# A decoder layer on one core: the vector constants moved to the other DMA queue, and wider idle products in two waits of TensorE

## The edit

The small tile `vec` (128 partitions x 101 numbers) is loaded from the sync engine's queue, behind its two pieces of x and ahead of the weights, and no longer from ScalarE's queue, where it lay ahead of the constants `ca`. Three idle products of 272 columns follow the sum of squares and one follows the spreading. In the wait for the top four, the four idle products of 128 columns behind the first bias products give way to one of 256 columns ahead of them and one behind; these read `xn2`, so a wait for it is added.

```diff
@@ block.sync
             for c in (0, 2):
                 spe.dma_start(xT[:, 2 * c:2 * c + 2, :], xT_in[:, 2 * c:2 * c + 2, :]).then_inc(xT_in_s[c], 16)
+            spe.dma_start(vec[:, :], vec_in[:, :]).then_inc(vec_in_s, 16)
             for n, (kind, a, w) in enumerate(LOADS):
@@ block.tensor
+            def keep_clock_long(bank, cols, n):
+
+                for _ in range(n):
+                    nc.tensor.matmul(ps[:, bank, 0:cols.shape[1]], ones, cols, start=True, stop=True)
+
...
             ins.then_inc(xsum_done, 1)
+            keep_clock_long(2, xsq[:, 0, :], 3)
             pe.wait_ge(rstd_ready, 1)
             for q in range(4):
                 ins = nc.tensor.matmul(ps[:, 3 + q, 0:Q], spread[32 * q:32 * q + 32, :], rx_std[32 * q:32 * q + 32, :],
                                        start=True, stop=True)
             ins.then_inc(rstd_done, 1)
+            keep_clock_long(2, xsq[:, 0, :], 1)
...
             pe.wait_ge(sel0_ready, 1)
             pe.wait_ge(logits_read, 1)
+            pe.wait_ge(xn2_ready, 1)
+            keep_clock_long(7, xn2[:, 0, 0:256], 1)
             up_bias(0)
-            keep_clock(7, 4)
+            keep_clock_long(7, xn2[:, 0, 0:256], 1)
             pe.wait_ge(mask_ready, 1)
@@ block.scalar
             for c in (1, 3):
                 act.dma_start(xT[:, 2 * c:2 * c + 2, :], xT_in[:, 2 * c:2 * c + 2, :]).then_inc(xT_in_s[c], 16)
-            act.dma_start(vec[:, :], vec_in[:, :]).then_inc(vec_in_s, 16)
             act.dma_start(ca[:, P:], ca_in[:, P:]).then_inc(const_in, 16)
```

## The program it belongs to

```python
h = concatenate([meta, x])                      # 272 x 1024
xn = rms_norm(h, norm_mix_g)
proj = xn @ w_in                                # split among attention, recurrence and gates
attn = mla_branch(proj[...], ...)               # 8 heads, causal, low-rank queries and keys
rec = rglru_branch(proj[...], ...)              # convolution of 4, gated linear recurrence
h = h + (sigmoid(g_a) * attn + sigmoid(g_r) * rec) @ w_out
h = h + moe_ffn(rms_norm(h, norm_ffn_g), ...)   # 32 experts, 1024 -> 2 x 1024 -> 1024, top 4
out = rms_norm(h, norm_final_g)[16:]

def moe_ffn(xt, ...):
    logits = xt @ w_router + b_router
    top_val, top_idx = top_k(logits, 4)
    gates = softmax(top_val)
    # every token through its four experts, results weighted by gates and added
```

## Baseline

| | before |
|---|---|
| device time, median of 3 | 1212.59 us |
| time of the profiled execution | 1215.92 us |
| its span in the trace | 1214.1 us |
| TensorE busy | 1161.9 us, 96% |
| DMA, mean rate over the span | 364 GB/s |
| granted TensorE clock, 5 to 9 us | 1.00 |
| granted clock, 9 to 10 us, then 10 to 16 us | 0.68, then 0.50 |
| granted clock, 285 to 286 us, then 286 to 292 us | 0.92, then 0.50 |
| vec: issued, then landed | 1.66 us, 9.16 us |
| TensorE idle between the sum of squares and the spreading | 7.28 to 9.81 us |
| weight issues waiting for up-projections, 240 to 330 us | 24.6 us in 5 waits |

### Profiler output for the unedited kernel

One profiled execution on the slowest core, in us unless ns is written; L12 is line 12 of the kernel. 1 busy time (PEld: TensorE's weight loads), 2 busy tenths in 40 slices (PEclk: granted clock), 3 DMA queues, 4 the chain that ended last, 5 costly groups with the idle time before them and its releaser, 6 DMA issues.

```text
span 1214.1 us, 12981 instructions
## 1 busy us (share of the span) xinstructions
PE 1161.9 (96%) x5656; PEld 540.3 (44%) x5656; DVE 311.7 (26%) x617; ACT 191.4 (16%) x401; POOL 0.2 (0%) x4
## 2 busy tenths in 40 slices
PE   8999999999999999999999999999999999999996
PEld 7767788856334333333343333333333333333332
DVE  4456530114122221222122221212121222121213
ACT  2256720102001101000011000100000000000002
POOL 0000000000000000000000000000000000000000
PEclk8999999998999999999999999999999999999998
DMA  9743423556999999999999999999999999999994
GB/s 376 304 163 111 172 90 145 203 235 237 401 429 428 427 428 428 429 426 428 429 426 429 425 429 428 427 428 428 428 428 428 428 429 425 430 427 428 428 427 169
DMA packets 36668, 442.46 MB, mean 364 GB/s; under 512 B 5312, under 2 KB 5824, under 8 KB 8320
## 3 DMA queue, kind: packets, MB, share of 16 engines
q1 hardware_dynamic: 33840, 439.14, 86.6%
q10 hardware_dynamic: 2768, 2.44, 0.6%
HBM read 440.52 MB, written 1.05 MB: 364 GB/s over the span
## 4 chain that ended last, share of the span: by engine, by line
PE 62%; DMA 35%; DVE 1%; ACT 1%; issue 0%; ACTq 0%; DVEq 0%
DMA ring<-in_w_exp_dram 23%; PE ps L853 19%; DMA work<-in_w_exp_dram 11%; PE ps L884 11%; PE ps L508 9%; PE ps L797 4%; PE ps L811 3%; PE ps L694 2%; PE ps L757 2%; PE ps L777 2%; PE ps L718 1%; PE ps L870 1%; PE ps L638 1%; PE ps L578 1%; PE ps L544 1%; PE ps L803 1%
## 5 line engine op out<-in xcount | busy, mean ns | idle before, releaser
L853 PE MATMUL ps<-ring,work 128*64 128x512 f32 x1504 | 338.2, 596 | 24.6 <-DMA ring<-in_w_exp_dram 24.5
L853 PEld LDWEIGHTS ps<-ring,work 128*64 128x64 f32 x1504 | 104.9, 137 | 249.9 <-issue 203.7
L1485 DVE TENSOR_TENSOR X<-ps,X 128x1024 f32<-128x1024 f32 x64 | 78.4, 1225 | 370.4 <-PE ps L811 370.4
L884 PE MATMUL ps<-ring,work 128*64 128x512 f32 x752 | 167.5, 596 | 0.0
L853 PE MATMUL ps<-work 128*64 128x512 f32 x544 | 123.2, 596 | 11.0 <-DMA work<-in_w_exp_dram 11.0
L508 PE MATMUL ps<-work,ring 128*128 128x256 f32 (+2 forms) x576 | 130.7, 384 | 0.0
L508 PEld LDWEIGHTS ps<-work,ring 128*128 128x128 f32 (+1 forms) x576 | 106.9, 188 | 18.6 <-issue 1.2
L1499 DVE TENSOR_SCALAR work<-ps 128x512 f32<-128x512 f32 x32 | 22.1, 692 | 337.8 <-PE ps L853 337.8
L1106 ACT ACTIVATE work<-work 128x512 f32<-128x512 f32 x32 | 20.1, 630 | 524.9 <-DVE work L1499 524.9
L884 PEld LDWEIGHTS ps<-ring,work 128*64 128x64 f32 x752 | 52.1, 137 | 98.0 <-issue 98.0
L853 PEld LDWEIGHTS ps<-work 128*64 128x64 f32 x544 | 37.9, 137 | 93.2 <-issue 73.3
(11 more groups left out here) (218 smaller groups left out, 645.7 us busy)
## 6 DMA issues: line engine op xcount, KB each, us to landing
ring<-in_w_exp_dram SPq DMA_DIRECT2D x141, 2048.0 KB, 46.4
work<-in_w_exp_dram SPq DMA_DIRECT2D x51, 2048.0 KB, 46.4
ring<-in_w_mix_dram SPq DMA_DIRECT2D x29, 1024.0 KB, 7.0
ring<-in_w_mix_dram SPq DMA_DIRECT2D x2, 576.0 KB, 18.7
X<-in_x_dram SPq DMA_DIRECT2D x2, 512.0 KB, 18.4
ring<-in_w_mix_dram SPq DMA_DIRECT2D x4, 256.0 KB, 19.9
out_dram<-X SPq DMA_DIRECT2D x2, 512.0 KB, 2.6
ring<-in_w_mix_dram SPq DMA_DIRECT2D x1, 640.0 KB, 11.4
```

The source lines that it names most:

```text
L853: ins = nc.tensor.matmul(ps[CAP * c:CAP * c + CAP, b, :], xeT[:, u // 2, k, CAP * (u % 2):CAP * (u % 2) + CAP], wu[:, k % SPAN, 512 * q:51 ...
L884: ins = nc.tensor.matmul(ps[CAP * c:CAP * c + CAP, 5, :], actT[:, j, CAP * g:CAP * g + CAP], wv[:, k, 512 * c:512 * c + 512], start=(f == ...
L1485: V.tensor_tensor(xi, ps[:, 6:8, :], xi, ALU.add).then_inc(scat_added, 1)
```

## Timing with the edit

Change in run time: -0.35%.

| | before | after |
|---|---|---|
| device time, median of 20 | 1215.51 us (1212.38 to 1217.74) | 1210.79 us (1209.69 to 1214.68) |
| ratio, 95% interval | | 0.9965 (0.9957 to 0.9974) |
| time of the profiled execution | 1215.92 us | 1210.67 us |
| its span | 1214.1 us | 1208.9 us |
| granted TensorE clock, mean over the span | 0.992 | 0.997 |

The change is 0.35% faster, 4.3 us by the ratio and 4.7 us by the medians. The three executions of before that stood ahead of the prediction had a median of 1212.59; twenty have 1215.51. In the table, landed is when the transfer had arrived. Both profiled executions took 1.8 us more than their span.

A forecast was written before the change was run, and what follows sets the result against it. The expert weight stream was taken to set the end, its early issues waiting for TensorE. Savings of 1.3 + 2.7 + 1.5 = 5.5 us took 1212.6 to about 1207.2 us, range 1205.0 to 1210.5.

The forecast's parts named there:

- That time won before 300 us reaches the end whole: Expert weight stream: TensorE time saved before about 300 us starts it earlier and moves the end nearly one for one.
- The first wait: Wait for x's norm at the start: first projection starts 1.3 us earlier and gains 2.7 us more at full clock.
- The clock term: First projection, 9.59 us mostly at clock 0.50: 2.7 us more if the idle products hold the clock.
- The start term: First projection starts near 9.9 us instead of 11.24, with vec landing near 7.5 and quicker spreading products: 1.3 us.
- the price of the three idle products: First wait: three products of 272 columns, about 0.46 us each, run past the reciprocal's new end: 0.37 us added.
- I credit 1.5 us of these 2.0: Second wait: gather starts about 1.1 us earlier and takes about 4.2 us instead of 5.10; 1.5 us credited.
- the 32-column products may let the clock fall: Second wait: the reason given for crediting only 1.5 of 2.0 us.
- From 1212.6: Starting level of the kernel before, from which the 5.5 us sum was taken to reach about 1207.2 us.

## Afterwards

### Why the prediction missed the time though most of its mechanism held

The main cause of the gain is the start of the kernel: with only its two parts (the vector constants moved, idle products in the first wait) the kernel took 1210.28 us against 1214.48, ratio 0.9967, where the whole change has 0.9965. The new idle products in the second wait, alone, gave 1.0004.

Two steps failed. The forecast started from a level of 1212.6 us for the kernel before, which twenty executions put at 1215.51; that is most of the miss. And it credited the new idle products of the second wait with 1.5 us over the old ones, which no run shows.

- **That time won before 300 us reaches the end whole.** Right. In all eight traces there are (two of the whole change, one of the kernel before, five of kernels with parts of the change) the time from the first product of the experts' up-projection to the end is 918.3 to 918.7 us, wherever it starts (289.95 to 297.52 us). From the end of the first projection to the router for the second half of the tokens it is 261.3 us in each of them as well, so the mixer absorbs nothing either.
- **The first wait (for the norm of x, at the start), forecast at 4.0 us (1.3 of start, 2.7 of clock).** Right in size: 4.0 us by the ratio of the kernel with only these parts (interval 2.4 to 5.6), and the first projection ends 2.9 to 3.9 us earlier than in the trace of before in the four traces of kernels with both parts. The clock term was 2.45 us (the first projection took 9.59 us before and 7.14 after). The idle products are needed for it: in all three traces without them the clock fell (with the constants moved alone the projection took 8.67 us), in all five with them it stayed at 1.00 (7.14 to 7.17 us, also with the products alone).

  The start term varied from trace to trace. The vector constants landed 1.8 to 2.0 us earlier, as forecast, and the first projection started at 9.84 to 10.80 us in the four traces with both parts, against 11.24 and 11.68 us in the two with an unchanged start: against the trace of before this is 0.77 us earlier in the first trace of the whole change and 0.44 in the second; the mean of the four is 1.2 us earlier than the mean of the two, where 1.3 were forecast.

  Two things moved it. The sum of squares ahead of it took between 1.42 and 2.05 us, though it is the same products in all kernels; and the first weights, which had landed at 8.8 us, now land at 9.7 to 10.7 us behind the vector constants and beside the large constant load, which moved up in its queue. In the second trace of the whole change the first projection waited 0.88 us for them, with the constants moved alone 1.09 us. The prediction did not have this wait. The same wait hid the price of the three idle products: they put the products that spread the norm over the partitions off by the 0.4 us of the forecast (8.49 us without, 8.88 with them), but the first projection started at 10.04 and 10.06 us, since its weights landed at 10.0 in both.
- **"I credit 1.5 us of these 2.0" for the second wait (between the router and the gather, for the top four).** This is the step of the mechanism that failed. No gain of that part over the old idle products is measured: 1.0004 alone (0.9992 to 1.0016, so at most 1.0 us), and 0.9965 with it against 0.9967 without it. The reasoning priced full speed correctly: the time from the first product of the router for the second half of the tokens to the first up-projection is 11.3 us instead of 13.3. (The gather, the products that collect each expert's tokens, became 3.81 us and not 4.2, but the up-projection then waited 0.45 us for ScalarE.) But it took the new products as what brings full speed. The same time, called stretch in the table, with what the clock did in it:

| kernel | idle products in the second wait | stretch | clock at 0.50 for about |
|---|---|---|---|
| before | 4 of 128 columns | 13.31 us | 6.8 us |
| constants moved alone | 4 of 128 | 12.84 | 3.4 |
| first wait's products alone | 4 of 128 | 12.83 | 3.4 |
| both parts of the start | 4 of 128 | 11.42 | 0 |
| second wait alone | 256 ahead, 256 behind | 15.02 | 10 |
| whole change | 256 ahead, 256 behind | 11.30 | 0 |
| whole change, again | 256 ahead, 256 behind | 15.03 | 10 |
| whole change without them | none | 13.32 | 6.8 |

  Either set of products goes with a held clock in one trace and with a lost one in another, and the same program gave 11.30 and 15.03 us. So the clock's course there is not settled by the program alone, and one trace of each kernel cannot price it. Why the two traces of one program differ there is not shown. The reason given for crediting only 1.5 us, that the 32-column products may let the clock fall, was the author's guess: in five of the six traces that lost the clock it had fallen before them, in the one without idle products about 0.1 us after the first of them began (282.75 us), and in the two that kept it they ran at 1.00 throughout, in 1.2 us. Some idle product there is probably worth 1.5 us: with none, the kernel took 1212.20 us against 1210.67 for the whole change; the intervals overlap, so this is likely and not shown.
- **"From 1212.6."** This step, the level of the kernel before that the gain is taken from, made the larger part of the miss. It was the median of three executions; twenty have 1215.51, and two of the three were among the three lowest of the twenty. (Beside the experiments, 29 executions had 1214.48 and nine 1215.40.) The forecast of 1207.2 missed 1210.79 by 3.6 us: 2.9 of them are the level and 0.8 the gain (5.5 forecast, 4.7 by the medians), less 0.1 of rounding. The three times alone spread over 3.15 us, and the profiled execution took 1215.92 us; both should have moved the level and widened the range.
- **What makes the spread.** In 38 further executions of the kernel before, 16 had a mean clock of 0.989 to 0.992 and spans of 1213.6 to 1216.3 us, 22 had 0.993 to 0.996 and spans of 1211.2 to 1213.1 us. Of the whole change's 24, three had 0.993 or 0.994 and 1212.3 to 1212.9 us, the others 0.996 to 0.999 and 1207.9 to 1211.0 us. The spread of times is thus largely the clock's; of those runs only the profiled ones show where it fell. The new products of the second wait alone did not change the shares (5 of 10 executions at 0.992 or less, against the 16 of 38). With both parts at the start and idle products of either kind in the second wait, only 4 of 32 fell into the slower group (0.993 or 0.994). So the change at the start may also make the long loss rarer; no run settles that.

### What to carry to other kernels

Idle products in a wait can hold TensorE's clock even where they do not fill it: with three of 272 columns and a fourth behind the next products the granted clock stayed at 1.00 in five traces of five and a 9.59 us projection took 7.14 to 7.17 us, also where TensorE still idled for 1.17 us. How few would have been enough was not tried. Whether a clock fell in a short, thinly used stretch can differ between runs of one program (here 1.00 throughout, and 0.50 for about 10 us), so a clock seen in one trace is a sample, and the part is to be priced by timing it alone. And a level for a forecast of absolute time is not taken from three executions when their spread (3.15 us) is over half as wide as the gain that is forecast (5.5).

### What the runs showed of the hardware

- Two traces of one program, with the same instructions in the same order, had the granted clock behind the router at 1.00 throughout in one and at 0.50 for about 10 us in the other; the gather took 3.81 and 6.50 us, the stretch 11.30 and 15.03 us. That costs 3.7 us of 1210.
- The clock could fall just after an idle product at full speed: with the wide product ahead of the experts' first bias products at 0.67 us, the next one took 1.22 us, in two traces (the second wait alone, and the second one of the whole change). In both the clock fell while TensorE was at the bias products between them, at about 286.1 and 282.8 us.
- At the very start the granted clock reads 1.00 in all eight traces, but the records are about as long as at 0.50 later: the first 18 of 128 columns took 4.21 us, 0.23 each, where eight such took 1.04 us, 0.13 each, at a granted clock of 1.00 later (274.73 us of before) and 1.96 us, 0.25 each, at 0.50 for most of them (285.69 us). The sum of squares behind them took 1.42 to 2.05 us, still at 1.00; one record of it took 0.22 us in the median in the trace of before and 0.32 in the first of the whole change.
- With the 50 KB load of the vector constants (vec) moved between queues, its neighbours' times moved too. From issue to landing vec took 7.5 to 7.9 us on ScalarE's queue (three traces), beside the 1 MB weight pieces on the other queue, and 5.5 to 5.7 us behind x on the sync engine's queue (five traces). The first weight piece took 6.9 to 7.1 us in the three and 7.6 to 8.6 us in the five, where it is issued behind vec; the 488 KB load of the constants ca took 10.6 to 11.5 us in the three and 6.5 to 8.9 us in the five, where it no longer has vec ahead of it. No run here isolates why.
